# Two chained transformer blocks on one core: the experts' weighted sum in PSUM inside the loop, and an earlier request for identity and parameters

### What does this kernel compute?

```python
def hier_moe(xn, ...):                     # xt: 256 x 1024
    g_idx = argmax(xt @ w_gr + b_gr)       # one of 4 groups
    top_v, top_i = top_k(logits of the 8 experts of the group, 2)
    wts = g_prob * softmax(top_v)
    # tokens are sorted by expert; for each block of one expert:
    h = silu(xb @ w_gate[e]) * (xb @ w_up[e])      # 1024 -> 512
    out = h @ w_down[e]                            # 512 -> 1024
    y = sum over the token's two experts of wts * out
x = first_block(x, ...)        # gmlp and hgrn2 mixers, then hier_moe, then rms_norm
x = second_block(x, ...)       # two attentions, then a product-key expert layer
```

### Which lines change?

Three things change. The outputs of a pair of experts are copied to one SBUF tile `y_pair` (64 rows each), and inside the loop four matmuls (`combine`) multiply it with the pair's routing weights and add into four PSUM banks that stay open over all 16 pairs; the stores, the reading back and the sixteen matmuls behind the loop are gone on this path. The weights of a pair are made by VectorE in the loop from keys that ones-by-diagonal matmuls spread over the partitions once. To free the four banks, gate, up, `turn` and `down` have one bank each instead of two, and `turn` uses one-record transposes for three of its four tiles. At the start, the identity and the parameters are requested ahead of the first weight chunk, the other constants after the second; VectorE makes the first leading half, ScalarE turns to the transposed input before the second half, and GpSimd does its first two halves ahead of a memset that waits for another load.

The path for an expert with more than 64 tokens keeps its stores to DRAM. The diff, cut to its core:

```diff
+            sp.dma_start(const[:, 0:P], dram["const"][:, 0:P]).then_inc(const_in, 16)
+            sp.dma_start(param[:, :], dram["param"]).then_inc(const_in, 16)
             for n in range(2):
                 load(n, w_in[IN1_ORDER[n]])
-                if n == 0:
-                    sp.dma_start(const[:, :], dram["const"]).then_inc(const_in, 16)
-                    sp.dma_start(param[:, :], dram["param"]).then_inc(const_in, 16)
+            sp.dma_start(const[:, P:], dram["const"][:, P:]).then_inc(rows_in, 16)
...
             for i, (first, width) in enumerate(IN2_COLS):
-                if i == 2:
-                    for b in range(2):
-                        sp.wait_ge(y_rows_in[b], 16)
...
-            pool.wait_ge(ws_in, 16)
-            pool.wait_ge(qk_zero, 3)
-            pool.memset(w_sT[CHUNK:P, :, 0:CHUNK], 0.0).then_inc(qk_zero, 1)
...
             for i in range(SPLIT_IN2):
                 for half in range(2):
                     pool_half(pool, i, half)
+                if i == 0:
+                    pool.wait_ge(ws_in, 16)
...
+                    pool.memset(w_sT[CHUNK:P, :, 0:CHUNK], 0.0).then_inc(qk_zero, 1)
...
             act_stats(act, 0)
-            for half in range(2):
-                act_half(act, 0, half)
             act.wait_ge(const_in, 32)
             act_nT_lead(act, 0, "gain1", nT_hi1)
+            act.wait_ge(half_hi, 1)
+            act_half(act, 0, 1)
...
             dve_xhat(dve)
+            ring_wait(dve, SPLIT[0][0])
+            dve.tensor_copy(half_lead(0, 0), half_view(ring[slot_of(SPLIT[0][0])], 0, 0)).then_inc(half_hi, 1)
             dve.wait_ge(const_in, 32)
...
-                def copy_store(e, pair, j, peeled):
+                def copy_out(e, j, dst):
                     act.wait_ge(down_done, 2 * e + 2)
-                    act.activation(y_blk[j][:, :], bank[6 + j][:, :], ACT.Copy).then_inc(y_act, 1)
-                    first = act.value_load(starts_i[0:1, bass.ds(e, 1)], min_val=0, max_val=SLOTS)
-                    act.wait_ge(y_act, e + 1)
-                    if j or not peeled:
-                        act.wait_ge(y_stored, 32 * e)
                     for half in range(2):
-                        act.dma_start(y_sorted[bass.ds(first, BLOCK), half * 512:(half + 1) * 512],
-                                      y_blk[j][half * BLOCK:(half + 1) * BLOCK, :]).then_inc(y_stored, 16)
+                        last = act.activation(y_pair[j * BLOCK:(j + 1) * BLOCK, half * 512:(half + 1) * 512],
+                                              dst[half * BLOCK:(half + 1) * BLOCK, :], ACT.Copy)
+                    last.then_inc(y_act, 1)
...
-            act.wait_ge(y_stored, 32 * N_EXPERTS)
-            for b in range(2):
-                act.dma_start(y_rows[:, 2 * b:2 * b + 2, :],
-                              y_sorted[b * T:(b + 1) * T].rearrange("(s p) d -> p s d", p=P)).then_inc(y_rows_in[b], 16)
...
             def expert_turn(dst, hidden):
-                for f in range(4):
-                    last = pe.matmul(dst[:, f * BLOCK:(f + 1) * BLOCK], hidden[:, f * P:(f + 1) * P],
-                                     ident[0:BLOCK, 0:BLOCK], start=True, stop=True)
+                pe.matmul(dst[:, 0:BLOCK], hidden[:, 0:P], ident[0:BLOCK, 0:BLOCK], start=True, stop=True)
+                for f in range(1, 4):
+                    last = pe.transpose(dst[:, f * BLOCK:(f + 1) * BLOCK], hidden[:, f * P:(f + 1) * P],
...
                 def product(e, j, kind, peeled):
                     if not peeled:
-                        pe.wait_ge((gate_sum, up_sum)[kind], e - 1)
+                        pe.wait_ge((gate_sum, up_sum)[kind], e)
...
-                                last = pe.matmul(bank[2 * kind + j][:, :], x_two[j][:, 4 * half + k, :], part[:, k, :],
+                                last = pe.matmul(bank[kind][:, :], x_two[j][:, 4 * half + k, :], part[:, k, :],
...
+                def combine(pair, first, last):
+                    pe.wait_ge(share_ready, 2 * pair + 2)
+                    pe.wait_ge(y_act, 2 * pair + 2)
+                    for use in range(4):
+                        half, t = divmod(use, NT)
+                        ins = pe.matmul(bank[4 + use][:, :], share[:, 0, t * P:(t + 1) * P], y_pair[:, half * 512:(half + 1) * 512],
+                                        start=first, stop=last)
...
+                with pe.Fori(2, PAIRS - 1) as pair:
                     for j in range(2):
                         e = 2 * pair + j
                         product(e, j, 0, False)
                         turn(e - 1, 1 - j, False)
                         product(e, j, 1, False)
+                        if j:
+                            combine(pair - 1, False, False)
                         down(e - 1, pair - 1 + j, 1 - j, False)
...
+                down(N_EXPERTS - 1, PAIRS - 1, 1, True, bank[0])
+                combine(PAIRS - 1, False, True)
-            pe.wait_ge(slot_wt_ready, 2)
-            for b in range(2):
-                pe.wait_ge(y_rows_in[b], 16)
-                for use in range(4):
-                    half, t = divmod(use, NT)
-                    for s in (2 * b, 2 * b + 1):
-                        last = pe.matmul(bank[use][:, :], slot_wt[:, s, t * P:(t + 1) * P],
-                                         y_rows[:, s, half * 512:(half + 1) * 512],
-                                         start=(s == 0), stop=(s == SLOTS // P - 1))
...
+                def share_of(pair, first):
+                    if not first:
+                        dve.wait_ge(combined, pair)
+                    dve.scalar_tensor_tensor(share[:, :, :].rearrange("p k t -> p (k t)"),
+                                             key_rows[:, :, :].rearrange("p k t -> p (k t)"), c("pair_key")[:, bass.ds(pair, 1)],
+                                             wt_rows[:, :, :].rearrange("p k t -> p (k t)"), ALU.is_equal, ALU.mult).then_inc(share_ready, 1)
+                    dve.wait_ge(share_ready, 2 * pair + 1)
+                    dve.tensor_tensor(share[:, 0, :], share[:, 0, :], share[:, 1, :], ALU.add).then_inc(share_ready, 1)
...
             for use in range(4):
                 half, t = divmod(use, NT)
-                dve.wait_ge(moe_done, use + 1)
+                dve.wait_ge(combined, PAIRS + use)
                 dst = h[:, t, half * 512:(half + 1) * 512]
-                dve.tensor_tensor(dst, bank[use][:, :], dst, ALU.add).then_inc(h_ready, 1)
+                dve.tensor_tensor(dst, bank[4 + use][:, :], dst, ALU.add).then_inc(h_ready, 1)
```

More of the change, by code:

```diff
@@ L305, in build @@
         hT = [acts(f"hT{j}", [P, 4, BLOCK], 48 + j) for j in range(2)]
-        y_blk = [acts(f"y_blk{j}", [P, 512], 8 + 2 * j) for j in range(2)]
+        y_pair = acts("y_pair", [P, D], 8)
+        diag = acts("diag", [P, 4, NT, P], 12)
+        key_at = acts("key_at", [P, 2, NT, N_EXPERTS], 50)
+        share = acts("share", [P, 2, T], 50)
+        key_rows = acts("key_rows", [P, 2, T], 72)
+        wt_rows = acts("wt_rows", [P, 2, T], 74)
         y_many = acts("y_many", [BLOCK, D], 12)
@@ L332, in build @@
         place_of = keep("place_of", [P, NT, N_EXPERTS])
+        place_key = keep("place_key", [P, NT, N_EXPERTS])
+        slot_key = keep("slot_key", [P, 2, NT])
         slot = keep("slot", [P, 2, NT])
@@ L952, in _ @@
                     pool_half(pool, i, half)
+                if i == 0:
+                    pool.wait_ge(ws_in, 16)
+                    pool.wait_ge(qk_zero, 3)
+                    pool.wait_ge(half_rest, 2)
+                    pool.memset(w_sT[CHUNK:P, :, 0:CHUNK], 0.0).then_inc(qk_zero, 1)
+                    pool.wait_ge(qk_zero, 4)
             pool.wait_ge(h_ready, 4)
@@ L1090, in _ @@
             for half in range(2):
-                act.wait_ge(wt_turned, half + 1)
-                act.activation(slot_wt[:, 2 * half:2 * half + 2, :].rearrange("p s t -> p (s t)"),
-                               bank[4 + half][:, :], ACT.Copy).then_inc(slot_wt_ready, 1)
+                act.wait_ge(rows_spread, half + 1)
+                act.activation((key_rows, wt_rows)[half][:, :, :].rearrange("p k t -> p (k t)"),
+                               bank[4 + half][:, :], ACT.Copy).then_inc(rows_kept, 1)
             act.wait_ge(starts_ready, 1)
@@ L1112, in many_scalar @@
                         act.dma_start(y_sorted[bass.ds(first + b * BLOCK, BLOCK)], y_many[:, :]).then_inc(many_stored, 16)
+                for half in range(2):
+                    act.wait_ge(many_turned, half + 1)
+                    act.activation(slot_wt[:, 2 * half:2 * half + 2, :].rearrange("p s t -> p (s t)"),
+                                   bank[4 + half][:, :], ACT.Copy).then_inc(many_weighted, 1)
                 many_scalar(0, True)
@@ L1117, in _ @@
                 act.wait_ge(many_stored, 16 * N_EXPERTS * BLOCKS_MAX)
-                act.nop().then_inc(y_stored, 32 * N_EXPERTS)
+                for b in range(2):
```

(148 more changed lines are left out.)

30 lines of the change are left out of this document (16 added, 14 removed).

### What did one profiled run look like?

How to read it: one execution, slowest core, us unless ns; L and a number is a source line. 1 busy time by engine, 2 the same in 40 slices (tenths; PEclk the granted TensorE clock), 3 DMA queues, 4 the chain that set the end, 5 groups by cost and what they waited for, 6 DMA issues and landing times. The chain is left out here.

```text
span 1760.4 us, 24814 instructions
## 1 busy us (share of the span) xinstructions
PE 1609.8 (91%) x9316; PEld 1298.0 (74%) x9316; DVE 1229.3 (70%) x1498; ACT 760.8 (43%) x990; POOL 392.9 (22%) x184
## 2 busy tenths in 40 slices
PE   6995899999988884999989998999999999999997
PEld 6954555555554442888768998999999988888886
DVE  3255888888887762866223999467777788888886
ACT  4423777777767652355223333666666400000000
POOL 5701211111111100000225889422322100000000
PEclk9997899999999997999989999999999999999999
DMA  7407799999999997332321444444444555555553
GB/s 299 165 1 299 294 428 429 429 427 428 428 427 429 427 359 286 144 144 96 144 96 73 168 167 166 149 152 153 147 144 144 185 187 192 193 194 196 195 195 120
DMA packets 51421, 409.32 MB, mean 233 GB/s; under 512 B 11160, under 2 KB 13336, under 8 KB 19096
## 3 DMA queue, kind: packets, MB, share of 16 engines
q1 hardware_dynamic: 45688, 397.86, 58.3%
q10 hardware_dynamic: 5664, 10.49, 1.6%
HBM read 397.85 MB, written 11.40 MB: 232 GB/s over the span
## 5 line engine op out<-in xcount | busy, mean ns | idle before, releaser
L2018 DVE TENSOR_TENSOR ring_rest<-ring,w_lead 128x2048 fp32r<-128x2048 f32 x128 | 296.6, 2357 | 44.7 <-ACT w_lead L1130 44.7
L1130 ACT ACTIVATE w_lead<-ring 128x2048 fp32r<-128x2048 f32 x128 | 237.7, 1903 | 56.4 <-PE bank L1548 42.8
L637 ACT ACTIVATE xhat<-h 128x1024 f32<-128x1024 f32 x6 | 6.3, 1057 | 444.4 <-DVE h L2335 350.1
L1548 PE MATMUL bank<-ring_rest,x_two 128*128 128x512 f32 x512 | 145.1, 407 | 36.1 <-DVE ring_rest L2018 36.0
L1548 PE MATMUL bank<-w_lead,x_two 128*128 128x512 f32 x512 | 152.7, 433 | 20.2 <-ACT w_lead L1130 12.0
L1288 ACT ACTIVATE lead<-raw 128x2048 fp32r<-128x2048 f32 x64 | 122.4, 1914 | 88.7 <-PE bank L1742 88.7
L1801 PE MATMUL bank<-lead,hid_hi 128*128 128x512 f32 x512 | 157.8, 390 | 1.3 <-DVE hid_lo L2310 1.2
L1801 PE MATMUL bank<-rest,hid_hi 128*128 128x512 f32 x512 | 157.7, 389 | 0.0
L1801 PE MATMUL bank<-lead,hid_lo 128*128 128x512 f32 x512 | 157.6, 389 | 0.0
L732 POOL TENSOR_TENSOR ring_rest<-ring,half_lead 128x2048 fp32r<-128x2048 f32 x20 | 92.3, 4623 | 278.4 <-ACT half_lead L726 278.3
L1742 PE MATMUL bank<-nT_hi,rest 128*128 128x256 f32 x1024 | 143.9, 283 | 8.8 <-POOL rest L1002 8.8
(11 more groups left out here) (323 smaller groups left out, 2745.6 us busy)
## 6 DMA issues: line engine op xcount, KB each, us to landing
ring<-in_w_gate SPq DMA_DIRECT2D x32, 2048.0 KB, 18.8
ring<-in_w_up SPq DMA_DIRECT2D x32, 2048.0 KB, 18.8
ring<-in_w_down SPq DMA_DIRECT2D x32, 2048.0 KB, 20.4
raw<-in_u SPq DMA_DIRECT2D x64, 1024.0 KB, 4.8
raw<-in_v SPq DMA_DIRECT2D x64, 1024.0 KB, 4.8
ring<-in_w_in SPq DMA_DIRECT2D x14, 2048.0 KB, 8.8
ring<-in_w_out SPq DMA_DIRECT2D x4, 2048.0 KB, 8.2
y_sorted<-y_blk ACTq DMA_DIRECT2D x64, 128.0 KB, 8.3
```

The lines of the kernel that those rows point to most:

```text
L1130: act.activation(w_lead[half][:, :, :], ring8(slot)[:, 4 * half:4 * half + 4, :], ACT.Copy).then_inc(w_lead_ready, 1)
L1548: last = pe.matmul(bank[2 * kind + j][:, :], x_two[j][:, 4 * half + k, :], part[:, k, :], start=(ready is w_lead_ready and half == 0 and k ...
L2018: dve.tensor_tensor(ring_rest8(slot)[:, part, :], ring8(slot)[:, part, :], w_lead[half][:, :, :].bitcast(F32), ALU.subtract).then_inc(w_re ...
```

### How long did it take before?

| what | value |
|---|---|
| time, median of 3 (lowest to highest) | 1764.5 us (1762.75 to 1765.18) |
| profiled execution: time, span | 1762.26 us, 1760.4 us |
| busy share of the span: PE, DVE, ACT, POOL | 91%, 70%, 43%, 22% |
| queue q1 (weights and inputs): moved, share of 16 DMA engines | 397.86 MB, 58.3% |
| queue q10 (expert outputs stored and read back): moved, share | 10.49 MB, 1.6% |
| stores of expert outputs `y_sorted<-y_blk` | 64 of 128.0 KB, landing 8.3 us after issue |
| reads back `y_rows<-y_sorted` | 2 of 1024.0 KB, landing 6.0 us after issue |

### What did the forecast say?

The prediction took full DMA engines to bound the loop, with TensorE and the splits taking over once they were relieved. Savings of 25 us behind the loop, 7 in it and 7 at the start made 39: 1725 us, range 1708 to 1742.

### Did it help?

Run time went down by 1.0%.

The changed kernel takes 1745.24 us (median of 4, 1742.15 to 1749.66) against 1763.62 us beside it: 18.4 us less, a ratio of 0.990 with a 95% interval of 0.9887 to 0.9914. It is faster, as the interval does not reach 1, but by half of the 39 us that were forecast, and 3 us above the upper end of the range.

The account below looks back on a forecast made before the run.

Parts of the forecast that it names:

- Behind the loop: From last up product to last add into h: about 17.5 us instead of 42.6, saving 25 us.
- In the loop: Expert loop: DMA relieved of up to 22 us, then TensorE and the chain of splits limit; 7 us kept.
- the stores: Expert loop: about 8.4 of the queue's 10.5 MB go, some 22 us of DMA time at most.
- The added matmuls: Expert loop: four more TensorE matmuls per pair, 3.4 to 3.9 us, with under 1 us back by shorter turns.
- strongest way to a slower kernel: Expert loop: combines lie bare, +43 us, store's DMA time not felt, giving 1775 us; chance of slower 0.04.
- At the start: Input projection: GpSimd paces it and starts near 13.5 instead of 20.77, saving 7 us.

### Why was the prediction half right?

**Main cause of the outcome.** The kernel got 18.4 us faster because the serial end of the experts' part, from the last up product to the last add into h, went from 42.6 to 16.8 us, while the expert loop, counted from the first expert's SiLU to the last one's, got 11.7 us longer (463.1 to 474.8 us), and it got longer because of the four matmuls that each pair adds. With these matmuls left out of the loop for the first 15 pairs, the loop took 451.6 us and the kernel 1718.7 us instead of 1745.2. In the two traces the first expert's SiLU comes 2.2 us earlier (185.13 against 187.29), the loop takes 11.7 us more, and from the last expert's SiLU to the last add it is 25.7 us less (43.2 before and 17.5 after). With the 3.8 us that the new start alone gave in timed runs in place of the 2.2, the balance is 18 us. The traced spans themselves differ by 12.8 us, as everything behind the last add took 3.4 us longer in the traced execution of the changed kernel, the slowest of its four; where these 3.4 us come from was not tried.

**Behind the loop: right.** The prediction expected 17.5 us in place of 42.6 from the last up product to the last add, as the sum of the steps left, with durations from rows of the kernel before. Measured: 16.8 us. The sum came out because most of these steps wait for the one before.

**In the loop: the wrong step.** The prediction had 7 us gained in the loop: up to 22 us of DMA time that the stores take, of which it expected TensorE's added matmuls and the chain of splits to leave 7. The loop got 11.7 us longer, so this term is off by 19 of the 21 us that are missing. Two things were weighed against each other, and only one of them was sized: the stores. The added matmuls, named at 3.4 to 3.9 us for each pair, got no term of their own in the sum, and they cost the loop 23 us.

- The stores were worth close to the 22 us, but DMA time is only a part of the reason, so the closeness is partly luck. Without them the kernel before took 1743.0 instead of 1762.5 us, its loop 18.5 us less. Part of that is bytes: over the last eleven experts weights and stores came at 428 GB/s, 15.3 us for each expert, and only there. Ahead of them it is ScalarE: with stores of one row instead of 64, issuing took 0.82 us instead of 1.15 us, and experts took 14.22 us instead of 14.54. The Trainium skill's page "DMA: Bandwidth & Descriptors" ("Rules for kernel authors") says that DMAs issued from several engines all run on the same 16 DMA engines and interleave, and that this only saves issue time. The trace agrees: stores on ScalarE's queue held back weights on SyncE's, over the last eleven experts 15.31 us for each with them, 14.22 us with nearly all their bytes gone.
- The combine's price was looked for in TensorE's busy share (91%), and 3.6 us for each pair seemed nearly to fit. What decides is where it stands. The timeline of the changed kernel at one such place, with what the other engines do:

```profile
567.36 1.98 PE L1571 MATMUL bank<-ring_rest,x_two 128*128 128x512 f32 x8
569.17 3.59 PE L1595 MATMUL bank<-y_pair,share 128*128 128x512 f32 x8
572.70 3.65 PE L1505 MATMUL bank<-ring,hT 128*64 128x512 f32 x16
576.28 2.11 PE L1571 MATMUL bank<-w_lead,x_two 128*128 128x512 f32 x8
576.40 1.20 ACT L1165 ACTIVATE y_pair<-bank 64x512 f32<-64x512 f32 x2 [2.32 <-PE bank L1505]
577.51 3.72 ACT L1144 ACTIVATE w_lead<-ring 128x2048 fp32r<-128x2048 f32 x2
579.46 4.49 DVE L2067 TENSOR_TENSOR ring_rest<-ring,w_lead 128x2048 fp32r<-128x2048 f32 x2 [2.25 <-ACT w_lead L1144]
```

Product, combine, down and the next gate product follow each other on TensorE with no idle time marked. ScalarE waits 2.32 us for the down product before it can copy and go on to the up splits, and so VectorE waits 2.25 us for a split. The first part of a combine hides behind the split of the next expert, and what comes after that is paid in full: with no matmul in the loop such an expert took 13.6 us, with two of them (1.8 us) 14.2, with all four (3.6 us) 15.9. TensorE's idle time lies in the other expert of the pair, which takes 14.6 us in each case, and isn't available there.

The prediction's strongest way to a slower kernel, combines that lie bare in the loop at 43 us while the stores' DMA time is not felt, had the first half of its mechanism right and its size too large, as part of a combine hides: with the combines the loop took 23 us more. Its second half was wrong: taking the stores out shortened the loop by 18.5 us.

TensorE's clock hides part of these differences. Single experts take longer than their neighbours where the granted clock reads 0.92 to 0.98 over the 50 us around them and not 1.00: four by 1.1 us in the kernel before, six by 1.6 us without the stores, five by 3.1 us without the combines, two by 3.1 us in the changed kernel. With these taken out (an estimate from one trace of each) the stores were worth 24 us and the combines cost 32 us. The rest of the loop's change, which is two copies for each expert instead of one, VectorE's weights and single banks, comes out at 7 us as measured (451.6 us with the new loop without combines, 444.6 us with the old one without stores), but at only 1 us with the low-clock experts taken out: most of the 7 us is the clock. None of these three was tried by itself.

**At the start: right sign, oversized.** The prediction had 7 us, from GpSimd starting that much earlier. GpSimd did start 8.1 us earlier, and the new start alone made the kernel 3.8 us faster (1758.7 against 1762.5 us, ratio 0.9977, 0.9968 to 0.9986). The step that failed is that GpSimd paced all twelve halves. TensorE paced them. The lines of the start, first before and then after (of the windows: length; busy PE, PEld, DVE, ACT, POOL; PEclk; DMA share; GB/s):
```profile
18.64 1.19 PE L753 MATMUL bank<-nT_hi,half_lead 128*128 128x256 f32 x4 [1.89 <-issue]
...
25.40 2.18 PE L753 MATMUL bank<-nT_hi,ring_rest 128*128 128x256 f32 x16 [1.37 <-POOL ring_rest L732]
...
31.46 1.91 ACT L726 ACTIVATE half_lead<-ring 128x2048 fp32r<-128x2048 f32 x1 [4.08 <-PE bank L753]
...
40.00:80.00 40.00, 40.00 (x248) 35.75 (x247) 7.84 (x8) 17.77 (x15) 33.19 (x8) 1.00 0.51 179
```
```profile
15.93 1.19 PE L763 MATMUL bank<-nT_hi,half_lead 128*128 128x256 f32 x4 [1.93 <-issue]
...
27.50 1.91 ACT L736 ACTIVATE half_lead<-ring 128x2048 fp32r<-128x2048 f32 x1 [3.80 <-PE bank L763]
...
40.00:80.00 40.00, 40.00 (x248) 35.75 (x247) 5.98 (x7) 18.87 (x16) 32.36 (x7) 1.00 0.52 181
```
TensorE is busy all 40 us from 40 to 80 us in both kernels. ScalarE writes a leading half only when TensorE has read the one whose place it takes, and GpSimd waits for ScalarE. So the projection gains what TensorE gains: it starts 2.7 us earlier, since the parameters no longer hold it up, and no longer waits 1.37 us for GpSimd's first half. The input projection's last matmul ends 3.95 us earlier (85.83 against 89.78). That the timed runs gained 3.8 us fits this, but the traces do not show how much of it reaches the experts: the first expert product started at 174.68 us with the new start alone, at 178.07 in the kernel before, and at 175.30 and 175.40 in two kernels with the old start and altered stores.

### What carries over to other kernels?

Price an operation that is added to a busy engine at its place in that engine's order: add it to the row of instructions that it stands in, and see which wait of another engine that row ends; the busy share of the stretch, 91% here, did not show it. The stores gave back their bytes late in the loop, where the DMA engines were the limit, and their issue time before that, where ScalarE's queue was. So read the pace (one marked instruction for each iteration) early and late in a loop, since the limit may change on the way. If an engine is started earlier, ask which engine is busy without a gap in that stretch: here that was TensorE, and 8.1 us for GpSimd came to 4 us for the projection.

### What did the runs show of the hardware?

TensorE's clock decides small differences between traces. Three windows of the changed kernel, inside the loop (columns as above):
```profile
340.00:344.00 4.00, 2.26 (x8) 1.22 (x8) 4.00 (x3) 2.94 (x3) 0.00 (x0) 1.00 1.00 430
344.00:348.00 4.00, 3.93 (x11) 2.81 (x12) 4.00 (x3) 2.78 (x3) 0.00 (x0) 0.51 1.02 430
348.00:350.00 2.00, 2.00 (x6) 1.59 (x5) 1.01 (x2) 0.73 (x2) 0.00 (x0) 0.50 0.97 377
```
TensorE had been busy for 2.26 of 4 us when the granted clock fell to 0.50, the 1.2 GHz level, and that expert took 18.97 us instead of 15.9. At the same place in a later pair (560 to 564 us) it was busy for 2.20 of 4 us and the clock stayed at 1.00, so this does not tell when the clock falls. In one trace of each, less combine work in the loop went with more of such stretches: five without combines, three with half of them, two with all. The Trainium skill's page "TensorE: Matmul & The Clock Gate" ("What's actually happening") says that there are two levels, 1.2 and 2.4 GHz, and that activity releases the lower one. The trace agrees: short windows read 1.00 or 0.50, and values between stand where a window spans a change. So two traces can differ by 2.6 to 3.0 us where the start of the kernel is the same: with 0.92 and 0.91 from 80 to 120 us the router matmuls began at 145.50 us in the kernel before, with 1.00 there at 142.53 and 142.94 us in two kernels with altered stores. A gain of a few us that is read from one pair of traces needs the timed runs beside it.
